# Expert weights of a mixture layer: the down pieces move from SyncE's DMA queue to ScalarE's

**Profiler page.** One profiled execution on the slowest core, in us unless ns is written; L12 is line 12 of the kernel. 1 busy time (PEld: TensorE's weight loads), 2 busy tenths in 40 slices (PEclk: granted clock), 3 DMA queues, 4 the chain that ended last, 5 costly groups with the idle time before them and its releaser, 6 DMA issues.

```text
span 1155.6 us, 13297 instructions
## 1 busy us (share of the span) xinstructions
PE 1100.5 (95%) x5254; PEld 480.6 (42%) x5254; DVE 242.5 (21%) x643; ACT 166.6 (14%) x337; POOL 4.9 (0%) x13
## 2 busy tenths in 40 slices
PE   8999999899999999999999999999999999999986
PEld 4878747534343434343434343433333333333421
DVE  1337523411111111112111111111111111111102
ACT  1315503300110101010101010101010101010101
POOL 0000100000000000000000000000000000000000
PEclk9999999999999999999999999999999999999998
DMA  9355235579999999999999999999999999999995
GB/s 370 165 236 238 83 140 225 221 303 430 427 428 428 431 428 426 399 430 428 428 429 429 427 429 428 429 428 428 429 429 429 428 429 428 428 429 428 429 428 215
DMA packets 32018, 433.97 MB, mean 376 GB/s; under 512 B 3808, under 2 KB 4192, under 8 KB 6272
## 3 DMA queue, kind: packets, MB, share of 16 engines
q1 hardware_dynamic: 31424, 431.63, 88.3%
q10 hardware_dynamic: 576, 2.10, 0.5%
HBM read 432.66 MB, written 1.05 MB: 375 GB/s over the span
## 4 chain that ended last, share of the span: by engine, by line
PE 70%; DMA 22%; DVE 5%; issue 1%; SPq 1%; ACT 0%; DVEq 0%; ACTq 0%
PE bank L781 42%; DMA mid<-in_w_gate_up 16%; PE bank L478 11%; DMA slots<-in_w_gate_up 4%; PE bank L794 4%; PE bank L730 3%; PE bank L752 3%; DVE work L1212 1%; DVE work L1210 1%; DVE work L1209 1%; DMA slots<-in_w_rest 1%; PE bank L827 1%; PE bank L668 1%; PE bank L467 1%; PE bank L679 1%
## 5 line engine op out<-in xcount | busy, mean ns | idle before, releaser
L781 PE MATMUL bank<-slots,work 128*64 128x512 f32 x2304 | 511.6, 594 | 11.0 <-DMA slots<-in_w_gate_up 11.0
L781 PEld LDWEIGHTS bank<-slots,work 128*64 128x64 f32 x2304 | 160.1, 137 | 342.1 <-issue 309.0
L1200 DVE TENSOR_SCALAR work<-bank 128x512 f32<-128x512 f32 x32 | 22.1, 692 | 490.5 <-PE bank L781 490.5
L781 PE MATMUL bank<-mid,work 128*64 128x512 f32 x512 | 114.2, 594 | 4.3 <-DMA mid<-in_w_gate_up 4.3
L1209 DVE TENSOR_SCALAR work<-bank 128x512 f32<-128x512 f32 x32 | 22.1, 692 | 235.0 <-PE bank L781 235.0
L794 PE MATMUL bank<-work 64*128 64x512 f32 x264 | 70.2, 628 | 0.7 <-ACT work L1414 0.7
L781 PEld LDWEIGHTS bank<-mid,work 128*64 128x64 f32 x512 | 36.1, 137 | 79.9 <-issue 67.1
L730 PE MATMUL bank<-memo,aug 128*64 128x512 f32 x256 | 66.6, 598 | 0.0
L752 PE MATMUL bank<-work,xn 128*128 128x128 f32 x512 | 64.2, 280 | 0.6 <-DVE work L1151 0.6
L752 PEld LDWEIGHTS bank<-work,xn 128*128 128x128 f32 x512 | 61.3, 196 | 1.6 <-DVE work L1151 0.8
L781 PE MATMUL bank<-gains_late,work 128*64 128x512 f32 x256 | 57.7, 592 | 0.4 <-DMA gains_late<-in_w_gate_up 0.4
(11 more groups left out here) (189 smaller groups left out, 623.6 us busy)
## 6 DMA issues: line engine op xcount, KB each, us to landing
slots<-in_w_gate_up SPq DMA_DIRECT2D x80, 2048.0 KB, 22.5
slots<-in_w_down SPq DMA_DIRECT2D x64, 2048.0 KB, 18.9
mid<-in_w_gate_up SPq DMA_DIRECT2D x32, 2048.0 KB, 22.8
gains_late<-in_w_gate_up SPq DMA_DIRECT2D x16, 2048.0 KB, 29.3
slots<-in_w_qk SPq DMA_DIRECT2D x1, 4096.0 KB, 26.2
slots<-in_w_mem_kv SPq DMA_DIRECT2D x1, 4096.0 KB, 14.3
slots<-in_w_o SPq DMA_DIRECT2D x1, 4096.0 KB, 22.3
slots<-in_w_rest SPq DMA_DIRECT2D x1, 2720.0 KB, 16.5
```

Source lines behind the costliest of these rows:

```text
L781: mm = nc.tensor.matmul(b[64 * n:64 * n + 64, :], lhsT(c), w[c // 4][:, c % 4, n * 512:(n + 1) * 512], start=(first and c == 0), stop=(c = ...
L1200: V.tensor_scalar(zg, bank[A_BANK][:, :], LIMIT, None, ALU.min).then_inc(gate_ready, 1)
```

**Starting point.**

| | before |
|---|---|
| time, median of 3 | 1157.72 us |
| profiled execution: time, span | 1157.57 us, 1155.6 us |
| TensorE matmul busy | 1100.5 us (95%) |
| VectorE, ScalarE busy | 242.5 us, 166.6 us |
| mean granted TensorE clock | 0.996 |
| queue of SyncE (q1) | 431.63 MB, 88.3% of 16 engines |
| queue of ScalarE (q10) | 2.10 MB, 0.5% |
| chain that ended last | PE 70%, DMA 22%, DVE 5% |

**Reference program.**

```python
def moe_ffn(a, w_router, b_router, w_gate_up, b_gate_up, w_down, b_down):
    t = a.reshape(-1, d)
    logits = (t @ w_router + b_router).astype(jnp.float32)
    top_v, top_i = lax.top_k(logits, TOP_K)              # 4 of 32
    top_w = jax.nn.softmax(top_v, axis=-1)
    gates = jnp.sum(jax.nn.one_hot(top_i, N_EXPERTS) * top_w[..., None], axis=1)
    y = jnp.zeros_like(t)
    for e in range(N_EXPERTS):
        gu = t @ w_gate_up[e] + b_gate_up[e]
        gate = jnp.minimum(gu[:, :D_EXPERT], SWIGLU_LIMIT)
        up = jnp.clip(gu[:, D_EXPERT:], -SWIGLU_LIMIT, SWIGLU_LIMIT)
        act = gate * jax.nn.sigmoid(SWIGLU_ALPHA * gate) * (up + 1.0)
        y = y + gates[:, e:e + 1] * (act @ w_down[e] + b_down[e])
```

**Change tried.** In the loop, the two down pieces are no longer issued by SyncE. ScalarE issues them on its own DMA queue, each after the same wait as before: piece 0 for the next expert once `down_used` is reached, piece 1 once `down_full` is, ahead of ScalarE's copy of the down product. SyncE keeps the gate and up pieces in their order, and no longer waits for the down product. ScalarE's last turn is taken out of the loop, since the last expert has no next one. The first expert's down pieces, ahead of the loop, stay on SyncE.

```diff
             def single_pieces(g, p, e):
                 refill(up_full, g, load_up, 1, p, e)
-                refill(down_used, g, load_down, 0, e)
-                refill(down_full, g, load_down, 1, e)
...
-            n_pairs = act.value_load(...) + 1
-            with act.Fori(0, n_pairs) as pair:
+            more_pairs = act.value_load(...)
+
+            def next_down(k, used, count, e):
+                act.wait_ge(used, count)
+                act.nop(nofuse=True)
+                act.dma_start(w_down[k].rearrange("p c n -> p (c n)"),
+                              A["w_down"][bass.ds(e, 1), k].rearrange("o p n -> p (o n)")).then_inc(down_loaded[k], 16)
+
+            def expert(g, p, last=False):
+                act.wait_ge(gate_ready, g + 1)
+                A_(sig, zg, ACT.Sigmoid, scale=ALPHA).then_inc(sig_ready, 1)
+                act.wait_ge(back_full, g + 1)
+                A_(back[:, p, :], bank[D_BANK][:, 0:S], ACT.Copy).then_inc(back_ready, 1)
+                act.wait_ge(actT_full, g + 1)
+                A_(actT.rearrange("p j h s -> p (j h s)"), bank[A_BANK][:, :], ACT.Copy).then_inc(actT_ready, 1)
+                if not last:
+                    next_down(0, down_used, g + 1, (g + 1) & (E - 1))
+                    next_down(1, down_full, g + 1, (g + 1) & (E - 1))
+                act.wait_ge(down_full, g + 1)
+                A_(res[:, p, :], bank[D_BANK][:, :], ACT.Copy).then_inc(res_ready, 1)
+
+            with act.Fori(0, more_pairs) as pair:
                 for p in range(2):
-                    g = 2 * pair + p
...
+                    expert(2 * pair + p, p)
+            expert(2 * more_pairs, 0)
+            expert(2 * more_pairs + 1, 1, last=True)
```

More of the change, by code:

```diff
@@ L1402, in _ @@
             act.wait_ge(rounds_ready, 1)
-            n_pairs = act.value_load(nit[0:1, 0:1], min_val=E // 2 - 1, max_val=S // SEATS * E // 2 - 1) + 1
-            with act.Fori(0, n_pairs) as pair:
-                for p in range(2):
-                    g = 2 * pair + p
[L1407 to L1414, removed]
+            more_pairs = act.value_load(nit[0:1, 0:1], min_val=E // 2 - 1, max_val=S // SEATS * E // 2 - 1)
+            def next_down(k, used, count, e):
[16 more added lines that the diff above has]
+            with act.Fori(0, more_pairs) as pair:
+                for p in range(2):
+                    expert(2 * pair + p, p)
+            expert(2 * more_pairs, 0)
+            expert(2 * more_pairs + 1, 1, last=True)
             A_(warm, warm, ACT.Sqrt)
```

**After the run.** Change in run time: +1.2%.

The changed kernel takes 1174.51 us (median of 4, 1170.46 to 1178.55) against 1157.62 us for the kernel before: ratio 1.0122, 95% interval 1.0086 to 1.0158. In a later set of runs it took 1174.67 us against 1162.26 us for the kernel before, ratio 1.0103 (1.0067 to 1.0139). By the ratios the change makes the kernel slower by 1.0 to 1.2%. The forecast had the direction, but 1164.0 us with 1155 to 1169 as its range was too low.

What follows compares the result with a forecast made beforehand. The prediction took the weight stream to bound the mixture loop, and summed 1157.7 + 9.1 (last up piece later) - 2.2 (hole regained) = 1164.6 us. It predicted 1164.0 us, range 1155 to 1169.

Steps and rivals of the forecast that it cites:

- The stream of weights bounds the loop, at 428 GB/s.: Mixture loop from about 255 us: bound by its weight stream at 428 to 429 GB/s; moving issues removes no byte.
- Two queues share the engines equally: End of the weight stream: equal sharing makes the last up piece land 9 us later relative to it; +9.1 us.
- The hole in the stream: Change of issue order, 413 GB/s for 60 us: most of the 2.2 us loss should be regained; -2.2 us.
- Everything behind the last up piece is unchanged, 25.8 us.: Work from the last up piece's landing to the end: stays at 25.8 us, so adds no time.
- ScalarE's issues delay nothing.: ScalarE's down piece issues, some 0.4 us each: delay only a copy that has 7 us of slack.
- The sum.: Whole kernel: 1157.7 + 9.1 - 2.2 = 1164.6 us, with 1164.0 us predicted; slower given 0.73.

**Why the direction was right and the size wrong.**

The main cause: the down pieces of the weights, on a queue of their own, overtake the last up piece, which TensorE needs sooner. This piece landed 1.7 us before the end of the weight stream instead of 9.1 us before it, so 7.4 us of transfer that had been hidden behind TensorE's last steps came ahead of them. With only the last expert's two down pieces put back on SyncE's queue, the kernel took 1.0046 times the time of the kernel before, where the changed kernel takes 1.0103 to 1.0122. With one queue and nothing changed but the last up piece put behind the last down pieces, it took 1.0091 times. Most of the rest comes of the same overtaking in the first four turns of the loop: with the down pieces of those turns back on SyncE's queue as well, and 44 others still on ScalarE's, the ratio was 0.9994 (0.9973 to 1.0014). In the profile of that kernel the 44 cost 3.4 us at TensorE's last wait for a piece, which the hole that is gone (2.2 us, below) offsets in part.

- **The stream of weights bounds the loop, at 428 GB/s.** Right. Both kernels run at 428 to 429 GB/s, with the DMA share at 1.01, whether one queue is in use or two.
- **Two queues share the engines equally, so that the last up piece lands within 1 us of the stream's end, 9.1 us later than before.** Right in mechanism, too large in size: measured were 1.7 us from the end, and 7.4 us. From 1130 to 1135 us, with pieces waiting on both, SyncE's queue moved 65 packets with 1.03 MB and ScalarE's 66 with 1.08 MB. From 1135 to 1141 us, where SyncE's packets were smaller on average, it was 111 and 114 packets but 0.94 and 1.61 MB: what is shared equally here is the count of packets. The down pieces landed 9.6 us after issue at the least and 14.2 us in the median, where one piece alone takes 4.9 us at 428 GB/s. The forecast took the transfer behind the last up piece before the change for two whole pieces, 9.8 us; it was 9.1 us. It also put the last down piece 7.5 us behind the up piece. That is the distance to the first of the last two (issued at 1110.9 us, the up piece at 1103.2 us); the last one, at 1114.3 us, was 11.1 us behind. The Trainium skill, "DMA: Bandwidth & Descriptors", section "Queues, rings and completion order", says that each DMA engine takes turns between the queues that have work, a packet at a time. The trace agrees, by the 111 and 114 packets. The same page of the Trainium skill, section "Issuing engines are not separate DMA queues", says that transfers of several issuing engines run on the same 16 DMA engines and interleave. The unchanged 428 GB/s agrees with it.
- **The hole in the stream, 2.2 us at the fifth turn, where SyncE's order of issue changes, is mostly regained, since SyncE no longer waits for the down product.** This step failed. The hole grew to 4.1 us (399 GB/s over 60 us), so the term was +2.0 us where the forecast had -2.2. The forecast looked at the order of SyncE's waits, but not at the same overtaking there. The second up piece of an expert landed at 474.95 us with both queues nearly drained. The next issue hung on the end of the half product that this piece had just released, at 478.67 us, and from 476 to 480 us the stream moved 86 GB/s. With the down pieces of the first four turns back on SyncE's queue, and no wait for the down product from the fifth turn on, there was no hole: the regained wait is worth what the forecast said, but only if no up piece was overtaken ahead of it. With SyncE still waiting for the down product, but the pieces on ScalarE's queue, the hole was 6.8 us and the ratio 1.0146. So the missing waits did not open the hole.
- **Everything behind the last up piece is unchanged, 25.8 us.** Not quite, and this term, put at nothing, measured 1.6 us. The wait before it grew from 1.24 to 3.4 us, the granted clock fell to 0.50 (1.2 GHz) as TensorE resumed, and the half product took 5.30 us instead of 3.68, in another execution 6.56. The Trainium skill, "TensorE: Matmul & The Clock Gate", "Part 1: The HAM clock gate", says that idle time lets the clock drop to half. The trace agrees here, with a granted clock of 0.50 behind the wait of 3.4 us.
- **ScalarE's issues delay nothing.** Right. They take 0.34 us each, and TensorE waited for a ScalarE copy in one place, 0.7 us, in both kernels.
- **The sum.** The profiled pair shows 2.0 + 7.4 + 1.6 = 11.0 us that belong to the change, against 6.9 forecast (the sum gave 1164.6 us; the 1164.0 us that was forecast has 0.6 us less and no term for it). The rest, up to the 17 us between the medians of the first set, is spread of the clock ahead of the loop as far as traces show it (1.9 us in one profile, 4.5 us in another), and what made two of the four executions 7 us longer stays open. In the later set, where the kernel before has that spread too, the medians differ by 12.4 us. The range allowed for neither the wrong terms nor the spread.

**What to carry to other kernels.**

Here, where a weight stream saturates the DMA engines, the one queue was a schedule: pieces landed in the order of their issue, and a second queue let some overtake others without moving a byte faster. What such overtaking costs is decided at the last piece that TensorE waits for, and where the stream runs dry: ask how much work stands behind that piece and how much transfer. A hole in the stream has to be traced to which piece was last in flight when it opened, since a wait removed from the issuing engine helps only if that wait was the one the stream hung on.

**What the runs showed of the hardware that was not expected.**

Waits of TensorE of the same length can be followed by either clock. Matmuls of the changed kernel in order of time (start, duration, and in brackets the wait before them):

```profile
730.55 5.35 PE L780 MATMUL bank<-slots,work 128*64 128x512 f32 x16 [2.40 <-DMA slots<-in_w_gate_up]
...
906.76 3.65 PE L780 MATMUL bank<-slots,work 128*64 128x512 f32 x16 [2.40 <-DMA slots<-in_w_gate_up]
...
1141.20 5.27 PE L780 MATMUL bank<-slots,work 128*64 128x512 f32 x16 [3.35 <-DMA slots<-in_w_gate_up]
```

In that trace all eight waits for a piece that lasted up to 1.91 us were followed by 3.65 us. The clock also differs between executions in the stretch ahead of the loop, for the same instructions: one chain of products that starts at 143 us took 21.73, 23.43 or 25.10 us. Rows of the chain, from the kernel before, the changed kernel, and the one with only the last expert's down pieces put back:

```profile
142.55 21.73 PE bank L478 x56
...
142.82 23.43 PE bank L477 x56
...
142.81 25.10 PE bank L479 x56
```
